# Second pass's first norm placed beside the first pass's output projection, and the end of the first routing beside the second pass's projections

### What does this kernel compute?

```python
def _layer(x, mod, lp, lambda_init, rope, ctx_k, ctx_v):
    shift1, scale1, gate1, shift2, scale2, gate2 = [mod[:, i] for i in range(6)]
    h = _modulate(_rmsnorm(x, lp['norm1_g']), shift1, scale1)      # first norm
    z = h @ lp['w_in']                                             # q, k, v, pooling, gates
    q, k, v, p, gl = jnp.split(z, [...], axis=-1)
    q = _rmsnorm(q, lp['q_norm_g']); k = _rmsnorm(k, lp['k_norm_g'])
    if rope is not None:                                           # latent tokens only
        q = _apply_rope(q, *rope); k = _apply_rope(k, *rope)
    ...                                                            # keys and values: own and cached
    o = _diff_attention(q, k_all, v_all, lam)
    ...
    merged = g[..., 0, :] * attn_out + g[..., 1, :] * pool_out
    x = x + gate1[:, None, :] * (merged @ lp['w_out'])             # output projection
    h2 = _modulate(_rmsnorm(x, lp['norm2_g']), shift2, scale2)     # second norm
    x = x + gate2[:, None, :] * _hier_moe(h2, lp)                  # routing to 2 of 16 experts
    return x, k, v
```

### What does the change do?

- In the first pass, `out_norm2` runs steps 0 to 7 and returns `step`; the second pass calls steps 8 to 19 (`tail`) beside its q and k units 0 to 11, each right behind the unit's matmuls.
- The load of the second pass's x, tile t, is issued in step t + 2, the norm's square, statistics and scaling (`N1`) are in step t + 5, its transposes and modulation (`N2`, tile by tile) in step t + 6. `norm_T` is left for the first pass.
- `router(0, 0)` gets one more pause (between scatters of tiles) and ends in steps 10 to 13; `router(0, 1)` runs in steps 11 to 19.
- `TR` of both passes writes to the two `xn` buffers in place of `hT`; the ranks move from PSUM bank 7 to bank 6; q and k transposes of units 0 to 9 use banks 4 and 5.
- The rotary tables move to `mixT` and are made in steps 0 and 1; the cached keys are loaded into `PL`, nine units into the projections.
- Of the 32 rotary adds of the second pass, 10 (n % 3 == 2) move from GpSimd to VectorE. Casts: 2 in the first pass's output projection (4 before), 8 in the second pass's units (6 before).

```diff
 def router(p, hf):
-        rankp = PS[7][:, 0:64]
+        rankp = PS[6][:, 256:320]
...
                     dma=('sct', t))
+            if p == 0:
+                yield
...
+    mixq = mixT[:].rearrange("p g t -> p (g t)").bitcast(F32)
+    ropet = [[mixq[:, ti * 1024 + k * 512: ti * 1024 + (k + 1) * 512].rearrange("p (t d) -> p t d", t=8) for k in range(2)]
+             for ti in range(2)]
+
+    def rope_table(ti):
+        Cg, Sg = ropet[ti]
+        gb_ = (gq_b, gk_b)[ti]
+        S.tt('pool', Cg, cosb, gb_.rearrange("p (o d) -> p o d", o=1).to_broadcast([128, 8, 64]), ALU.mult)
...
     def out_norm2(p, wtmp):
...
         def mid(s_):
+            if p == 0 and s_ < 2:
+                rope_table(s_)
             if p == 0 and s_ in C_AT:
                 conv(*convs.pop(0), after=())
...
         def TR(t):
...
-            S.cp('act', hT[:, :, t * 128:(t + 1) * 128], bv)
+            S.cp('act', xn[t % 2][:].rearrange("p (k s) -> p k s", k=8), bv)
...
+        xnb = [KR[:, 9344 + i * 1024:10368 + i * 1024] for i in range(2)]
+
+        def N1(t):
+            S.act(KR[:, 8320:9344], x1[:, t, :], AF.Square, accum_out=ss[:, t:t + 1])
+            rms_stat(t, 1)
+            S.ts('dve', xnb[t % 2], x1[:, t, :], rstd[:, t:t + 1], None, ALU.mult, None)
+
+        def N2(t):
+            bv = PSb[7].rearrange("p (c t) -> p c t", c=8)
+            for c in range(8):
+                S.tr(bv[:, c, :], xnb[t % 2][:, c * 128:(c + 1) * 128], ident[:])
+            for c in range(8):
+                dst = hT[:, c, t * 128:(t + 1) * 128]
+                if c % 2 == 0:
+                    S.act(dst, bv[:, c, :], AF.Identity, bias=modT2[:, c, 1:2], scale=a1T2[:, c, 1:2])
+                else:
+                    S.ts('dve', dst, bv[:, c, :], a1T2[:, c, 1:2], modT2[:, c, 1:2], ALU.mult, ALU.add)
+
+        rt = {}
+
+        def step(s_):
             if 0 <= s_ - 2 < 8:
                 HB(s_ - 2)
+            if p == 0 and 0 <= s_ - 5 < 8:
+                N1(s_ - 5)
             if s_ < 8:
                 MM(s_)
...
             if 0 <= s_ - 2 < 8:
                 TR(s_ - 2)
+            if p == 0 and 0 <= s_ - 6 < 8:
+                N2(s_ - 6)
             if s_ < 8:
                 PM(s_)
+            if p == 0 and 0 <= s_ - 2 < 8:
+                t = s_ - 2
+                S.dma('sp', x1[:, t, :], x[1024 + t * 128: 1152 + t * 128, :], ('xl', t))
             mid(s_)
...
             if 0 <= s_ - 3 < 8:
                 RT(s_ - 3)
             if s_ == 6:
-                r0 = router(p, 0)
-            if 6 <= s_ <= 9:
-                next(r0)
...
+                rt[0] = router(p, 0)
+            if 6 <= s_ <= (9 if p == 1 else 13):
+                next(rt[0], None)
+            if s_ == 9 and p == 1:
+                for _ in rt[0]:
                     pass
+            if p == 0:
+                if s_ == 11:
+                    rt[1] = router(p, 1)
+                if 11 <= s_ <= 19:
+                    next(rt[1], None)
+
+        for s_ in range(8 if p == 0 else 11):
+            step(s_)
+        if p == 0:
+            return step
...
-    def run_pass(p):
+    def run_pass(p, tail=None):
...
-        if p == 1:
-            xload(1)
...
-        norm_T(a1T2[:, :, p], modT2[:, 0:8, p])
-        if p == 0:
-            late_consts()
+        if p == 0:
+            norm_T(a1T2[:, :, p], modT2[:, 0:8, p])
+            late_consts()
...
-                S.tt('pool', t1, t1, t2, ALU.add)
+                S.tt('dve' if n % 3 == 2 else 'pool', t1, t1, t2, ALU.add)
                 S.tt('pool', g8(qkb[b2]), g8(t1), rsb, ALU.mult)
...
-            if p == 1 and n % 6 == 1:
+            if p == 1 and n % 4 == 1:
                 conv(*convs.pop(0), after=())
...
-            bk = 6 + (n % 2)
+            bk = (4 if p == 1 and n < 10 else 6) + (n % 2)
...
             if s_ < NQK:
                 qk_M(s_)
+            if p == 1 and s_ < 12:
+                tail(s_ + 8)
+            if p == 1 and s_ == 9:
+                cache_load()
...
-    C_AT = (1, 3, 5, 7)
+    C_AT = (1, 4)
...
-    run_pass(0)
-    run_pass(1)
+    run_pass(1, run_pass(0))
```

More of the change, by code:

```diff
@@ L652, in router @@
         if p == 1 and hf == 1:
-            S.mm(PS[7][:, 64:80], onesb[:], MBX[:, 16, :], True, True)
+            S.mm(PS[6][:, 320:336], onesb[:], MBX[:, 16, :], True, True)
         yield
@@ L690, in router @@
                     dma=('sct', t))
+            if p == 0:
+                yield
         if p == 1 and hf == 1:
-            S.cp('dve', cnt[:], PS[7][:, 64:80])
+            S.cp('dve', cnt[:], PS[6][:, 320:336])
             S.cp('dve', cnti[:, 0:16], cnt[:])
@@ L716, in router @@
             S.tt('dve', dmy[:], dmy[:], dtab[:, 0:64], ALU.mult)
+    mixq = mixT[:].rearrange("p g t -> p (g t)").bitcast(F32)
[5 more added lines that the diff above has]
+        S.tt('pool', Cg, cosb, gb_.rearrange("p (o d) -> p o d", o=1).to_broadcast([128, 8, 64]), ALU.mult)
+        g4 = gb_.rearrange("p (a s d) -> p a s d", a=2, s=2)
+        for sidx in range(2):
+            for a_ in range(2):
+                c0 = a_ * 32 + sidx * 16
+                S.tt('pool', Sg[:, :, c0:c0 + 16], sinb[:, :, c0:c0 + 16],
+                     g4[:, a_, 1 - sidx, :].rearrange("p (o d) -> p o d", o=1).to_broadcast([128, 8, 16]), ALU.mult)
     def out_norm2(p, wtmp):
@@ L743, in MM @@
             xs = x1[:, t, :]
-            S.act(KR[:, 8320 + (t % 2) * 1024:8320 + (t % 2 + 1) * 1024], xs, AF.Square, accum_out=ss[:, t:t + 1])
+            S.act(KR[:, 8320:9344], xs, AF.Square, accum_out=ss[:, t:t + 1])
             rms_stat(t, 1)
@@ L757, in TR @@
                 S.tr(bv[:, c, :], hb8[:, t, c * 128:(c + 1) * 128], ident[:])
-            S.cp('act', hT[:, :, t * 128:(t + 1) * 128], bv)
+            S.cp('act', xn[t % 2][:].rearrange("p (k s) -> p k s", k=8), bv)
         def RT(t):
             for kc in range(8):
-                S.mm(lgp[:, t, 0:20], hT[:, kc, t * 128:(t + 1) * 128], rw[:, kc, :], kc == 0, kc == 7)
-        for s_ in range(11):
+                S.mm(lgp[:, t, 0:20], xn[t % 2][:, kc * 128:(kc + 1) * 128], rw[:, kc, :], kc == 0, kc == 7)
+        xnb = [KR[:, 9344 + i * 1024:10368 + i * 1024] for i in range(2)]
[15 more added lines that the diff above has]
+        def step(s_):
             if 0 <= s_ - 2 < 8:
                 HB(s_ - 2)
+            if p == 0 and 0 <= s_ - 5 < 8:
+                N1(s_ - 5)
             if s_ < 8:
@@ L781, in out_norm2 @@
             if s_ == 6:
-                r0 = router(p, 0)
-            if 6 <= s_ <= 9:
-                next(r0)
-            if s_ == 9:
-                for _ in r0:
-                    pass
+                rt[0] = router(p, 0)
[3 more added lines that the diff above has]
+                for _ in rt[0]:
+                    pass
+            if p == 0:
[7 more added lines that the diff above has]
+            return step
         if p == 1:
@@ L791, in out_norm2, with cache_load @@
             pass
-    def run_pass(p):
+    def run_pass(p, tail=None):
         nseq, L = (4, 256) if p == 0 else (1, 1024)
-        if p == 1:
-            xload(1)
+        if p == 0:
+            norm_T(a1T2[:, :, p], modT2[:, 0:8, p])
+            late_consts()
+        ckb = PLb[:, 0:4096].rearrange("p (j c) -> p j c", j=4)
+        def cache_load():
             S.dma('sp', g1b[:], g1row[0:1, :].to_broadcast([128, 1024]), 'g1b', kin=[('g1row', 0), ('g1row', 512)])
-        norm_T(a1T2[:, :, p], modT2[:, 0:8, p])
-        if p == 0:
-            late_consts()
-        else:
             for jt in range(4):
-                S.dma('pool', mixT[:, jt, :], ck[jt * 128:(jt + 1) * 128, :], ('ckl', jt))
+                S.dma('pool', ckb[:, jt, :], ck[jt * 128:(jt + 1) * 128, :], ('ckl', jt))
                 S.dma('pool', vtok[:, 8 + jt, :, 0:128],
@@ L812, in run_pass @@
         vst = [mrg_f[:, i * 512:(i + 1) * 512] for i in range(8)]
[L813 to L825, removed]
         qk_units = {}
@@ L964, in run_pass @@
                 for h in range(8):
-                    S.tr(bv[:, h, :], mixT[:, jt, h * 128:(h + 1) * 128], ident[:])
+                    S.tr(bv[:, h, :], ckb[:, jt, h * 128:(h + 1) * 128], ident[:])
                 S.cp('act', kT[:, :, 1024 + jt * 128: 1024 + (jt + 1) * 128], bv)
@@ L1194, in run_pass @@
             W.release(uaj)
-        out_norm2(p, wtmp)
+        return out_norm2(p, wtmp)
     X1b_ = X1[:].bitcast(BF16)
```

### What does the profiler show before the change?

The page is one execution under the profiler, slowest core; times in us unless marked ns, Lnnn a source line. Parts: engine busy times, 40 slices in busy tenths (PEclk is TensorE's granted clock), DMA queues, the critical chain, the costliest instruction groups (busy, mean ns, idle before and its releaser), DMA issues.

```text
span 1405.5 us, 24852 instructions; the slowest of 8 cores (1379.4 to 1405.5 us)
## 1 busy us (share of the span) xinstructions
PE 1050.9 (75%) x7800; PEld 586.5 (42%) x7800; DVE 634.1 (45%) x1414; ACT 617.5 (44%) x988; POOL 532.6 (38%) x449
## 2 busy tenths in 40 slices
PE   0189896699982278698888999998219867868784
PEld 0144343444441233244555664443115445445552
DVE  0155536622286276742223323227616445535554
ACT  2246656632242344447888993224213323333240
POOL 2036322443395398802023124329432213313223
PEclk9999897689996599899999999999559989988998
DMA  9987959977999999999999756789979978879644
GB/s 228 152 112 126 191 127 154 130 151 87 119 171 169 181 202 131 132 123 116 111 112 109 103 90 169 104 120 162 224 243 305 281 167 228 243 199 244 124 88 78
DMA packets 122139, 221.60 MB, mean 158 GB/s; under 512 B 12588, under 2 KB 72012, under 8 KB 121432
## 3 DMA queue, kind: packets, MB, share of 16 engines
q0 software_dynamic: 92480, 127.02, 66.7%
q1 hardware_dynamic: 18408, 48.21, 11.2%
q10 hardware_dynamic: 11056, 44.04, 9.9%
HBM read 273.03 MB, written 89.06 MB: 258 GB/s over the span
## 4 chain that ended last, share of the span: by engine, by line
PE 50%; DMA 13%; issue 12%; DVE 9%; POOL 8%; ACT 5%; POOLq 1%; DVEq 1%; another core or an unknown queue 0%; ACTq 0%; SPq 0%
PE psall L130 28%; PE psall L1351 8%; PE psall L128 6%; DMA y<-screp,effi 5%; POOL ACC L153 4%; PE psall L1377 4%; PE psall L133 4%; DMA ring<-w_ada 3%; DMA X<-x 3%; ACT PL L150 2%; DVE PL L153 1%; POOL PL L153 1%; DVE PL L163 1%; POOL X L153 1%; DVE ACC L153 1%
## 5 line engine op out<-in xcount | busy, mean ns | idle before, releaser
L150 ACT ACTIVATE PL<-psall 128x1024 bf16<-128x1024 f32 x224 | 211.5, 1058 | 22.0 <-PE psall L130 21.5
L130 PE MATMUL psall<-ring,hT 128*128 128x512 bf16 x768 | 181.6, 387 | 0.0
L128 PE MATMUL psall<-X,PL 128*128 128x129 bf16 x1792 | 151.7, 229 | 20.9 <-DVE ACC L163 9.5
L130 PE MATMUL psall<-hT,ring 128*128 128x512 bf16 x640 | 150.0, 389 | 0.8 <-ACT ACC L173 0.8
L1388 POOL DMA_INDIRECT y<-PL,effi x32 | 47.5, 1485 | 257.1 <-DVE PL L1383 148.8
L128 PEld LDWEIGHTS psall<-X,PL 128*128 128x128 bf16 x1792 | 108.8, 101 | 75.6 <-issue 73.3
L153 DVE TENSOR_TENSOR PL<-psall,PL 128x512 f32<-128x512 f32 x64 | 44.0, 691 | 142.5 <-PE psall L130 135.7
L130 PEld LDWEIGHTS psall<-ring,hT 128*128 128x128 bf16 x768 | 73.9, 99 | 80.1 <-issue 5.1
L130 PE MATMUL psall<-ACC,KR 64*128 64x256 bf16 x896 | 93.4, 285 | 12.5 <-ACT PL L150 8.3
L150 ACT ACTIVATE PL<-psall,cpkb 128x512 bf16<-128x512 f32 x64 | 43.5, 687 | 132.4 <-PE psall L130 132.4
L130 PEld LDWEIGHTS psall<-hT,ring 128*128 128x128 bf16 x640 | 63.7, 100 | 79.2 <-issue 8.3
(11 more groups left out here) (198 smaller groups left out, 1973.9 us busy)
## 6 DMA issues: line engine op xcount, KB each, us to landing
X<-x SPq DMA_DIRECT2D x32, 512.0 KB, 15.8
ring<-w_in POOLq DMA_DIRECT2D x14, 1024.0 KB, 37.9
ewb<-ew_gate POOLq DMA_DIRECT2D x14, 1024.0 KB, 34.5
ewb<-ew_up POOLq DMA_DIRECT2D x14, 1024.0 KB, 32.2
ewb<-ew_down POOLq DMA_DIRECT2D x28, 512.0 KB, 28.1
ring<-w_ada POOLq DMA_DIRECT2D x12, 1024.0 KB, 37.3
ACC<-ewb ACTq DMA_DIRECT2D x5, 2048.0 KB, 22.0
X<-ewb ACTq DMA_DIRECT2D x3, 3072.0 KB, 22.2
```

What stands on the lines that cost most here:

```text
L128: return self.add('pe', lambda e: e.matmul(out, lhsT, rhs, start=start, stop=stop, skip_group_check=True), [lhsT, rhs], [out])
L130: return self.add('pe', lambda e: e.matmul(out, lhsT, rhs, start=start, stop=stop), [lhsT, rhs], [out])
L150: return self.add('act', lambda e: e.activation(out, in_, func, **kw), ins, outs)
```

### What were the times without the change?

| | |
|---|---|
| median of 3 runs | 1408.43 us (1401.08 to 1410.16) |
| profiled execution | 1407.04 us |
| its span, slowest core (core 4) | 1405.5 us; the other cores 1379.4 to 1392.7 us |
| granted TensorE clock, mean | 0.892 to 0.903 on the eight cores |
| busy shares of the span | TensorE 75%, VectorE 45%, ScalarE 44%, GpSimd 38% |
| queue of the casting DMAs (q0) | 127.02 MB, 66.7% of 16 engines' span |

### What was expected?

Transfers were taken to bound the kernel where the change acts, then GpSimd the 32 units. 51 - 20 - 15.6 + 12.8 = about 28 us saved: 1408.4 to 1380 us, 8 times in 10 between 1358 and 1402 us.

### Did it help?

The edit cost 2.9% of the run time.

The changed kernel takes 1451.53 us (1446.53 to 1522.84) against 1408.85 us before: ratio 1.0289, 95% interval [1.0245, 1.0332]. It is slower by about 40 us (0.0289 x 1408.85); 1380 us had been forecast. The ratio leaves out the execution of 1522.84 us, in which the cores of one die ran in a slower state, at a mean granted clock of 0.786 to 0.805. Nearly all of it stands in one stretch. On core 4 the first v projection of the second pass starts at 604.38 us before and at 639.36 us after, 35.0 us later; the whole span grew by 39.4 us (1405.5 to 1444.9).

What follows compares the result with a forecast made beforehand.

Steps and rivals of the forecast that it cites:

- routing and norm work on VectorE and ScalarE fits beside the projections: Second pass's q and k projections: routing and norm work put beside them fits, so the sum has no cost for it.
- It can hide up to the 51 us of the two transfers ... about 20 us of that to stay: Before the second pass's projections: early loads hide the tile store (13.58 us) and x load (37.43 us), except about 20 us.
- forecast late loads: Second pass's x arrives late, queues being full; ScalarE, VectorE, then TensorE wait for the first tiles; about 20 us stays.
- Ten adds of 1.281 us leave GpSimd, 12.8 us.: Second pass's units, taken as bound by GpSimd: moving ten adds off it saves 12.8 us.
- The scatters, 15.6 us of GpSimd,: 16 scatters that ran inside the gap before; most now fall into the stretch GpSimd bounds, costing 15.6 us.
- The way to the slower side: Late loads block ScalarE and VectorE, holding up output projection and first units; delayed weight loads; about 1425 us; slower by over 1%: 0.08.

### Why was the prediction wrong?

**The main cause.** The second pass's norm, taken apart into single tiles and put between the steps, is what made the kernel slower. Four arrangements separate it, all with the early loads; ratios to the kernel before:

| | routing ahead of the units | routing beside the units |
|---|---|---|
| norm in one block | 0.997 | 1.0052 |
| norm tile by tile | 1.0199 | 1.0289 (the change) |

Down a column, the norm tile by tile costs 0.0229 and 0.0237, about 33 us (24 to 41 us with the intervals of both ratios on the left). The left column is the clean one: the two kernels differ in nothing but the norm (each ratio is to executions of the kernel before that were taken beside it). On the right, the block arrangement also runs four of the twelve steps ahead of the units and has the last tile's store and load, 12.99 and 18.55 us, in its chain of waits. Along a row, the routing beside the units costs 0.0082 and 0.0090, about 12 us (4 to 21 us on the lower row). Within these errors the two add up. With neither, the kernel took 0.997 of its time before (0.9931 to 1.0009): early loads and all that was moved for them gave back about 4 us, which is not clear of nothing.

**The step that failed: "routing and norm work on VectorE and ScalarE fits beside the projections".** It was judged by busy time, and by busy time it was true: on core 4, in the stretch from the output projection to the v projections VectorE was busy 140 of 249 us and ScalarE 98. But the work comes as a chain that alternates between the two, in queues worked in order. A step is: square and statistics on ScalarE, scaling on VectorE, eight evictions of 128 columns from one bank (4.0 us), then the products and sum on VectorE of the unit (one projection of q or k for one tile of 128 tokens), for which ScalarE waits. One such turn took 8.8 us, and the next three, with pieces of the routing in them, 11.0, 12.7 and 10.0 us, where a unit had taken about 3.6 us on average; with the norm in one block and the routing still beside the units, the first six turns took 3.0 to 6.3 us. The same chain stretched the output projection: from its first residual add to its last it took 41.4 us before, 47.9 us with the loads early and the norm in one block, and 60.7 us in the change; with the norm tile by tile and the routing ahead of the units it took 60.5 us. TensorE and GpSimd waited behind it.

**Why tile by tile costs so much more than a block.** In the block, 16 evictions of 512 columns took 776 ns (ScalarE) and 544 ns (VectorE) each; tile by tile, 64 evictions of 128 columns take 457 and 343 ns, so a quarter of the columns costs 59% and 63% of the time. The sum rises from 10.6 to 25.6 us, and it stands in the chain. The Trainium skill, VectorE: DVE Perf Modes, section The TRN2 errata, says that a fixed latency is paid for each instruction with an SBUF source, so that many small tiles pay it many times; these rows show the like for a PSUM source. Both engines read one bank, one after the other: with four evictions on ScalarE and then four on VectorE, in place of turn about, a tile still took 3.8 us and the kernel the same time (1.0281). The Trainium skill, PSUM — Partial Sum Buffer, section PSUM bank collisions raise a hardware error, says that two engines at once in the same partitions of one bank raise an error, ScalarE's reads against VectorE's included; the kernel keeps them apart, and no two of the 64 evictions on core 4 overlap. With one multiply of 1024 columns on VectorE and the add on GpSimd in place of the eight, 14 of the 33 us came back (1.0192; 4 to 23 us with the intervals). The rest of the 33 us is put down to the other links of the chain; that is argued from the trace, since moving the whole step behind the unit's own work gave 1.0218 with an interval that overlaps 1.0289.

**"It can hide up to the 51 us of the two transfers ... about 20 us of that to stay."** In the change the transfers were hidden entirely: no wait for x is left on core 4, and a load lands in 13.3 us where it took 35.2 us. The forecast late loads did not come. The term was mis-sized for another reason. The chain of waits names only what came last; under the wait for x, VectorE had been working the routing for some 25 us, and the block norm follows in any case. With the loads early and nothing else beside the units, the first unit came 15 us nearer to the end of the output projection on core 4, not 31; 6.5 us of that went into the output projection and 4.6 us into the units, and the kernel took 0.997 of its time before.

**"Ten adds of 1.281 us leave GpSimd, 12.8 us."** They left (41.0 to 28.3 us), and nothing was gained: the units took 119.2 us against 114.6 us with nothing beside them, VectorE and GpSimd both busy for about 82 of 119 us. The trace points to the loads of the cached keys and values, which the change put between the units: GpSimd issues the eight of them there, and VectorE waits 5.81 us for the adds behind them. No run put the adds, the casts or these loads back alone, so their shares in the 4.6 us are open.

**The rotary tables** had no term in the sum. Moved into the first two steps, they stand in the chain of the output projection with 4.33 and 4.34 us, where 1.67 us of them had stood in the chain before. The 6.5 us by which that stage grew, with the norm in one block and nothing beside the units, are put down to them from the trace; no run moved them back.

**The scatters, 15.6 us of GpSimd,** were to lengthen a stretch that GpSimd bounds. They took 16.7 us, but GpSimd bounded little of that stretch: it waited 28.4 us for VectorE ahead of the first scatter and 24.6 us ahead of its adds, while VectorE waited 12.8 us for it, 8.7 of them behind two scatters and the eight loads of the cached keys and values. No run moved the scatters alone; what they cost is part of the 12 us of the routing.

**The way to the slower side** was named as blocked ScalarE and VectorE that hold up the output projection and the first units, 1425 us. That is what happened, by the norm's own chain and not by loads, and it was given too small a chance.

**TensorE's clock** followed. In the units the mean granted clock fell from 0.91 to 0.78 of the full 2.4 GHz. TensorE had waited for up to 12.4 us at a time in front of the first twelve units, and eight of these took 2.7 to 3.6 us for their eight matmuls, against 1.89 us at the full level; the group of 256 rose from 65.2 to 74.3 us. No run held the clock apart from the waits.

### What carries over to other kernels?

Before hiding a wait, ask what else ran under it: the gap is worth only what is left when the second longest chain is followed through it. Work fits beside other work only if its chain fits; count the length of one turn through the in-order engines, hand-overs and all, and not the sum of busy time. Cutting a block into single tiles to pipeline it multiplies small instructions on a shared bank, so price the narrow instruction from a row before cutting. What is moved to make room (here tables and loads of cached keys) costs where it lands, and needs a term in the sum too.

### What did the runs show of the hardware?

Evictions from PSUM with scale and bias, from the traces of the change (128 columns) and of the kernel before (512 columns): 457 ns for 128 columns and 776 ns for 512 on ScalarE, 343 and 544 ns on VectorE. A straight line through the two points gives an estimate of about 350 ns and 276 ns that do not depend on the width (457 - 128 x 319/384; 343 - 128 x 201/384). One 1024-column multiply out of PSUM on VectorE took 1217 ns, and an in-place add of 1024 bf16 columns on GpSimd 1898 ns.
